# Encoder layer on eight cores: per-token mean squares taken from token-major rows through ScalarE's DMA queue, with a new order of work

**Profile.** One profiled execution on the slowest core, in us unless ns is written; L12 is line 12 of the kernel. 1 busy time (PEld: TensorE's weight loads), 2 busy tenths in 40 slices (PEclk: granted clock), 3 DMA queues, 4 the chain that ended last, 5 costly groups with the idle time before them and its releaser, 6 DMA issues.

```text
span 1207.8 us, 28755 instructions; the slowest of 8 cores (1198.8 to 1207.8 us)
## 1 busy us (share of the span) xinstructions
PE 1144.2 (95%) x9548; PEld 550.7 (46%) x9548; DVE 853.7 (71%) x1610; ACT 689.7 (57%) x1029; POOL 276.2 (23%) x410
## 2 busy tenths in 40 slices
PE   2799999999999999999999999999999999999985
PEld 0444444444444444444444444444444444444442
DVE  4534767858576785867678586777858677785877
ACT  3435565756466575646657564565756556574654
POOL 4101121312112131221213122121222212122225
PEclk9999999999999999999999999999999999999998
DMA  9983325224343523435352343525234352522424
GB/s 212 206 150 89 91 89 159 107 104 113 123 127 116 159 99 123 106 126 127 114 163 102 118 110 123 127 106 165 85 126 109 125 140 106 158 58 88 117 81 175
DMA packets 61488, 148.61 MB, mean 123 GB/s; under 512 B 7456, under 2 KB 40480, under 8 KB 59168
## 3 DMA queue, kind: packets, MB, share of 16 engines
q1 hardware_dynamic: 58752, 138.75, 37.8%
q0 software_dynamic: 2016, 7.87, 4.0%
q10 hardware_dynamic: 576, 0.15, 0.1%
HBM read 85.66 MB, written 33.55 MB: 99 GB/s over the span
## 4 chain that ended last, share of the span: by engine, by line
PE 77%; DVE 9%; issue 6%; DMA 4%; ACT 2%; POOL 1%; DVEq 0%; ACTq 0%; SPq 0%; POOLq 0%
PE ps L432 17%; PE ps L443 15%; PE ps L589 15%; PE ps L544 9%; PE ps L494 8%; PE ps L513 4%; PE ps L524 3%; DMA sb_Wp<-w_in 2%; PE ps L485 2%; DMA sb_XT<-xT 2%; DVE sb_XTOK L968 1%; PE ps L533 1%; PE ps L556 1%; ACT sb_PT L693 1%; DVE sb_PT L860 1%
## 5 line engine op out<-in xcount | busy, mean ns | idle before, releaser
L432 PE MATMUL ps<-sb_XN,sb_Wp 128*128 128x512 bf16 x1152 | 269.1, 379 | 1.4
L443 PE MATMUL ps<-sb_XN,sb_Wp 128*128 128x512 bf16 (+1 forms) x1024 | 232.5, 376 | 2.7 <-ACT sb_TH L677 2.1
L693 ACT ACTIVATE sb_PT<-ps 128x1024 bf16<-128x1024 f32 x188 | 191.6, 1022 | 71.8 <-PE ps L513 71.5
L432 PEld LDWEIGHTS ps<-sb_XN,sb_Wp 128*128 128x128 bf16 x1152 | 106.2, 98 | 133.9 <-issue 20.6
L860 DVE TENSOR_TENSOR sb_PT<-sb_PT,sb_ET 128x1024 bf16<-128x1024 bf16 x192 | 139.6, 754 | 29.3 <-ACT sb_PT L693 29.2
L1037 POOL TENSOR_TENSOR sb_MA<-sb_TO,sb_SGA 128x256 bf16<-128x256 f32 x128 | 90.3, 706 | 301.5 <-DVE sb_TO L874 295.2
L743 ACT ACTIVATE sb_TH<-sb_XTOK 128x1024 bf16<-128x1024 f32 x60 | 63.3, 1055 | 163.0 <-DVE sb_XTOK L968 129.0
L443 PEld LDWEIGHTS ps<-sb_XN,sb_Wp 128*128 128x128 bf16 x1024 | 95.8, 98 | 113.6 <-issue 12.6
L975 DVE SCALAR_TENSOR_TENSOR sb_XTOK<-sb_XTOK,sb_SS,sb_fgb 128x1024 f32<-128x1024 f32 x60 | 90.7, 1512 | 77.0 <-POOL sb_SS L1046 77.0
L589 PE MATMUL ps<-sb_Wo,sb_MTC 128*128 128x512 bf16 x512 | 131.1, 379 | 0.0
L589 PE MATMUL ps<-sb_Wo,sb_MTA 128*128 128x512 bf16 x496 | 127.5, 379 | 0.8 <-ACT sb_PT L693 0.5
(11 more groups left out here) (101 smaller groups left out, 1446.1 us busy)
## 6 DMA issues: line engine op xcount, KB each, us to landing
sb_R<-sb_HB SPq DMA_DIRECT2D x256, 135.0 KB, 3.3
sb_XT<-xT SPq DMA_DIRECT2D x15, 2048.0 KB, 8.5
sb_XTOK<-xtok SPq DMA_DIRECT2D x60, 512.0 KB, 3.4
y<-sb_XTOK SPq DMA_DIRECT2D x60, 512.0 KB, 2.7
sb_Wp<-w_in POOLq DMA_DIRECT2D x9, 512.0 KB, 28.0
sb_XT<-xT SPq DMA_DIRECT2D x4, 512.0 KB, 8.0
sb_R<-xT SPq DMA_DIRECT2D x1, 2048.0 KB, 17.6
sb_Wo<-w_out POOLq DMA_DIRECT2D x4, 512.0 KB, 24.5
```

Source lines behind the costliest of these rows:

```text
L432: m = t.matmul(P, lhsT=weight(kc, c0, 128), rhs=xn_of(stage[1], kc, x0, 512), start=(kc == 0), stop=(kc == KC - 1))
L443: m = t.matmul(out, lhsT=weight(kc, c0, 128), rhs=x, start=(kc == 0), stop=(kc == KC - 1))
L693: a.activation(out=PT[:, i % 2, kb, :, :], in_=PSA[:, b:b + 2, :], func=AF.Exp, scale=0.125, bias=kbias[:, kcol:kcol + 1] if edge else 0.0 ...
```

**Timings so far.**

- time before, median of 3 runs: 1234.72 us (1208.66, 1234.72 and 1276.88)
- the profiled execution: 1209.44 us
- its span on the slowest core (cores 1198.8 to 1207.8): 1207.8 us
- PE busy: 1144.2 us, 95%
- DVE busy: 853.7 us, 71%
- ACT busy: 689.7 us, 57%
- POOL busy: 276.2 us, 23%
- granted TensorE clock, by core: 0.993 to 0.995
- PE busy in 0 to 20, 20 to 40, 40 to 60 us: 1.61, 11.98, 15.98 us
- PE busy in 200 to 300, 600 to 800, 800 to 1000 us: 99.49, 198.90, 198.97 us
- DMA busy share in 20 to 80 us, in 600 to 800 us: 1.01 to 1.05, 0.39
- moved by DMA: 148.61 MB

**Computes.**

```python
def rms_norm(x, g):
    y = x * lax.rsqrt(mean(x * x, axis=-1) + EPS)
    return y * g

def hybrid_layer(x, ...):                     # x: (B, L, 1024)
    h = rms_norm(x, norm_g)
    proj = h @ w_in                           # 1024 -> 2816
    q, k, v, g_attn, u_conv, g_conv = split(proj)
    attn = windowed_gqa(q, k, v, sink)        # |t-s| <= 128, ALiBi, per-head sink
    conv = silu(layer_norm(depthwise31(glu(u_conv))))
    mix = concat([attn * silu(g_attn), conv * silu(g_conv)])
    return x + mix @ w_out

def trunk(x, ...):
    return rms_norm(hybrid_layer(x, ...), final_g)
```

**Change tried.** From unit 3 on (`BY_ROWS`), the mean squares are taken otherwise. ScalarE's own DMA queue loads the unit's tokens row by row, in four loads of 128 tokens x 1024 channels (`xq`, 512 KB each), into the tile that held the squares. ScalarE squares each load with a sum along the row into a column of `SU` (`sq`, same size as before). GpSimd adds EPS and raises to -0.5 (`rr`), ScalarE's queue writes the 512 values to a row in device memory (`rw`, 2 KB) and reads it back to all 128 partitions (`rd`, 256 KB), and `xn` multiplies by that tile instead of the PSUM bank. `ss` and `rb` are left only for units 0 to 2. The steady tables of PE, ACT, DVE, POOL and SP are new, as are the third blocks of the first tables: `ss` and `sq` of unit 2 stand later there. The channel-major load of unit 2 now waits for weight slice 4, the loads of w_out wait for the shifted copies `R` of unit 1 instead of that x, and GpSimd's diagonal matrices (`dg`) wait for the Newton steps of unit 1.

```diff
@@ -32,43 +32,43 @@
 
 
 PE_ORDER = """
-    rb@4 cv0@0 sc02@6 cv1@1 sc10@6 cv2@5 sb0@0 sc11@6 sb1 cv3@2 k@6 pv00@5 v@4 oa0@2 pv01@5 ob0
-    gl0@1 oa1@2 sc12@6 ob1 tr0@5 gl1@4 gv0@1 gv1@4 pv10@1 pv11@5 oa2@2 sc20@6 ob2 gl2@1 sc21@6 gv2@4
-    sc22@6 tr1@5 ss0@2 gl3@3 sc30@6 gv3@1 pv20@5 sc31@6 sb2 ss1 ga0@4 pv21@1 ss2 ss3 sb3 sc32@6 q0@3
-    ga1@6 tr2@1 q1@7 oa3@2 ob3 pv30@5 q2@4 lnm@0 lnr@1 ga2@6 q3@2 pv31@5 ga3@3 gc0@2 sc00+1@6 gc1@4
-    tr3@5 sc01+1@6 gc2@2 gc3@3
+    cv0@4 rb@2 sc02@0 cv1@5 sc10@6 sc11@0 cv2@4 cv3@5 sb0@0 sb1 oa0@6 ob0 k@1 pv00@7 pv01@4 oa1@2
+    v@6 gl0@1 sc12@6 ob1 gl1@4 sc20@6 tr0@5 pv10@1 gv0@2 gv1@6 oa2@4 ob2 gl2@1 pv11@4 sc21@2 sc22@6
+    gv2@5 gl3@3 sc30@4 sc31@6 sb2 sb3 gv3@1 ga0@2 sc32@6 tr1@0 q0@4 q1@6 pv20@5 oa3@0 pv21@4 ob3
+    pv30@7 ga1@3 lnr@1 lnm@0 q2@5 ga2@7 q3@2 pv31@4 tr2@6 ga3@3 gc0@5 gc1@4 sc00+1@0 sc01+1@6 gc2@2
+    tr3@5 gc3@3
 """
 ACT_ORDER = """
-    gct3-1 ex01 ya0 ex02 yb0 ya1 ex10 yb1 ex11 ya2 yb2 ya3 ke yb3 ve sq0 gt0 oq0 mt0 ex12 gt1 oq1
-    sq1 ex20 oq2 ex21 ex22 gt2 mt1 sq2 gt3 ex30 ex31 sq3 ex32 gat0 gat1 mt2 qe0 qe1 oq3 qe2 ta0 gat2
-    qe3 ta1 gat3 gct0 ex00+1 ta2 gct1 mt3 ta3 gct2
+    ex01 ya0 ex02 yb0 ya1 yb1 ex10 ex11 gct3-1 xq0 ya2 yb2 ke sq0 xq1 oq0 ve ya3 yb3 ex12 gt0 oq1
+    gt1 ex20 mt0 sq1 xq2 oq2 ex21 gt2 ex22 sq2 xq3 ex30 gt3 ex31 ex32 qe0 gat0 mt1 sq3 gat1 qe1 oq3
+    ta0 rw ta1 qe2 mt2 qe3 gat2 rd gat3 gct0 ta2 ex00+1 gct1 mt3 gct2 ta3
 """
 DVE_ORDER = """
-    xn0 y3-1 gcd2-1 xn1 xn2 gcd3-1 xn3 mu01 mu02 mu10 pd00 mu11 od0 pd01 of0 mu12 od1 gu0 pd10 of1
-    gu1 pd11 od2 of2 mu20 gu2 mu21 mu22 pd20 gu3 mu30 mu31 pd21 va vb gad0 mu32 vc vd gad1 pd30 od3
-    td0 td1 y0 gad2 pd31 td2 y1 gcd0 gad3 td3 of3 y2 gcd1 mu00+1 xs+1
+    xn0 gcd2-1 mu01 xn1 y3-1 xn2 gcd3-1 mu02 xn3 od0 mu10 mu11 pd00 pd01 of0 od1 mu12 pd10 gu0 of1
+    gu1 od2 mu20 pd11 gu2 mu21 mu22 va mu30 mu31 gu3 of2 vb mu32 vc vd gad0 pd20 od3 pd21 pd30 td0
+    td1 gad1 y0 td2 pd31 y1 gad2 td3 gad3 gcd0 y2 of3 gcd1 mu00+1 xs+1
 """
 POOL_ORDER = """
-    yp0 z3-1 yp1 ma00 yp2 op0 ma01 op1 ma10 ma11 op2 yp3 ma20 ma21 op3 ma30 z0 ma31 z1 z2
+    yp0 yp1 z3-1 op0 ma00 yp2 ma01 op1 op2 yp3 ma10 ma11 ma20 rr ma21 z0 ma30 ma31 op3 z1 z2
 """
 SP_ORDER = """
-    ldt st0 xl2 st1 xl3 st2 xl0+1 R st3 xl1+1
+    st0 xl2 st1 ldt st2 xl3 R xl0+1 st3 xl1+1
 """
 
 
 PE_FIRST = (
     "ss0@4 ss1 ss2 ss3",
     "rb@3 ss0@4 ss1 ss2 ss3 k@0 v@1 rb+1@6 gl0@2 gv0@5 gl1@7 gv1@0 gl2@1 gv2@2 gl3@5 gv3@3",
-    "k@7 v@0 gl0@1 gv0@2 gl1@5 gv1@3 ss0@4 ss1 gl2@7 gv2@0 ss2 ss3 gl3@1 gv3@2 q0@5 q1@3 q2@6 q3@7 "
-    "ga0@0 ga1@1 ga2@2 ga3@5 gc0@0 gc1@1 gc2@2 gc3@3")
+    "k@7 v@0 gl0@1 gv0@2 gl1@5 gv1@3 gl2@7 gv2@0 gl3@1 gv3@2 q0@5 q1@3 q2@6 q3@7 "
+    "ss0@4 ss1 ga0@0 ss2 ss3 ga1@1 ga2@2 ga3@5 gc0@0 gc1@1 gc2@2 gc3@3")
 ACT_FIRST = (
     "sq0 sq1 sq2 sq3",
     "sq0 sq1 sq2 sq3 ke ve gt0 gt1 gt2 gt3",
-    "sq0 sq1 ke ve et sink gt0 gt1 sq2 sq3 gt2 gt3 qe0 qe1 qe2 qe3 gat0 gat1 gat2 gat3 gct0 gct1 gct2 gct3")
+    "ke ve et sink gt0 gt1 gt2 gt3 sq0 sq1 qe0 qe1 qe2 qe3 sq2 sq3 gat0 gat1 gat2 gat3 gct0 gct1 gct2 gct3")
 DVE_FIRST = (
     "va vb vc vd",
     "xn0 xn1 xn2 xn3 va vb vc vd xs+1 xn0+1 xn1+1 xn2+1 xn3+1 gu0 gu1 gu2 gu3",
-    "et gu0 gu1 gu2 half gu3 va vb vc vd gad0 gad1 gad2 gad3 gcd0 gcd1 gcd2 gcd3")
+    "et gu0 gu1 gu2 half gu3 gad0 va vb gad1 vc vd gad2 gad3 gcd0 gcd1 gcd2 gcd3")
 POOL_FIRST = (
     "w0 w1 w2 w3 w4 w5 w6 w7 w8 w9 dg0 dg1 dg2 dg3 w10 w11 w12 w13",
     "",
...
 OUT_STAGES = ("ha", "oa", "ob", "od", "oq", "op", "of", "st", "xl")
-HALO_STAGES = ("rb", "xn", "k", "ke", "v", "ve", "gl", "gv", "gt", "gu")
+HALO_STAGES = ("xn", "k", "ke", "v", "ve", "gl", "gv", "gt", "gu")
 UNIT_STAGES = ("xs", "q", "qe", "ga", "gat", "gad", "gc", "gct", "gcd", "R")
-PREP_STAGES = ("ldt", "sq", "ss")
+PREP_STAGES = ("ldt", "sq")
+ROW_STAGES = ("xq", "rr", "rw", "rd")
+BY_ROWS = 3
 ROOT_STAGES = ("va", "vb", "vc", "vd")
...
                 x, lo, hi = p + 3, 0, n_win
+            elif kind in ROW_STAGES:
+                x, lo, hi = p + 3, BY_ROWS, n_win
+            elif kind in ("rb", "ss"):
+                x, lo, hi = p + (2 if kind == "rb" else 3), 0, BY_ROWS - 1
             elif kind in ROOT_STAGES:
...
-    xtok_d = din("xtok", [2, 4096, D])
+    xtok_d = din("xtok", [2, SEGT, D])
...
+    row_d = nc.dram_tensor("row", [1, 512], F32, kind="Internal").ap()
...
-        nhalf = sb("nhalf", [128, 1], F32)
+        nhalf = sb("nhalf", [128, 4], F32)
...
         SS = sb("SS", [128, 4], F32)
+        SU = sb("SU", [128, 4], F32)
...
+        XQ = XSQ[:, :, :, :].rearrange("p a b c -> p (a b c)").bitcast(F32)
+        RB = XQ[:, 0:512]
         X0 = PT[:, :, :, :, :].rearrange("p a b c d -> p (a b c d)")[:, 0:KC * 512].rearrange("p (k c) -> p k c", k=KC)
...
         s_sum, s_rs, s_yo = sem("sum"), sem("rs"), sem("yo")
+        s_xq, s_usq, s_ur, s_rw, s_rd, s_xnd = sem("xq"), sem("unit_sq"), sem("unit_root"), sem("row_out"), sem("row_in"), sem("xn_done")
...
             return free[use[stage][0]]
+        def normalised(engine, u):
+            if u < BY_ROWS:
+                released(engine, ("rb", u, ()))
+            else:
+                engine.wait_ge(s_xnd, u - BY_ROWS + 1)
...
-                            released(h, ("rb", 0 if x == 2 else x - 1, ()))
+                            normalised(h, 0 if x == 2 else x - 1)
+                        if x == 2:
+                            h.wait_ge(s_w[4], 16)
                         h.dma_start(out=x_of(x)[:, :, :].rearrange("p k c -> p (k c)"),
...
-                        released(h, ("rb", n_win, ()))
-                    h.dma_start(out=place, in_=xtok_d[n // 32, 128 * (n % 32):128 * (n % 32) + 128, :]).then_inc(loaded, 16)
+                        normalised(h, n_win)
+                    h.dma_start(out=place, in_=xtok_d[n // 32, 128 * (n % 32) + 128:128 * (n % 32) + 256, :]).then_inc(loaded, 16)
                 elif kind == "st":
...
-                    released(t, ("rb", x, ()))
+                    normalised(t, x)
                 for n in first_use.get(stage, ()):
...
                     p = ix[0]
+                    if x >= BY_ROWS:
+                        a.wait_ge(s_xq, 16 * (4 * (x - BY_ROWS) + p + 1))
+                        a.activation(out=XQ, in_=XQ, func=AF.Square, scale=1.0 / 32,
+                                     accum_out=SU[:, p:p + 1]).then_inc(s_usq, 1)
+                        continue
                     if x == 0:
...
                     a.activation(out=XSQ[:, p % 2, :, :], in_=x_of(x)[:, 2 * p:2 * p + 2, :], func=AF.Square).then_inc(s_xsq, 1)
+                elif kind == "xq":
+                    p = ix[0]
+                    if p:
+                        a.wait_ge(s_usq, 4 * (x - BY_ROWS) + p)
+                    elif x == BY_ROWS:
+                        filled(a, ("ss", x - 1, (0,)))
+                    else:
+                        normalised(a, x - 1)
+                    at = 256 + 512 * ((x - 1) % per_seg)
+                    rows = xtok_d[(x - 1) // per_seg, at:at + 512, :].rearrange("(p f) d -> p f d", f=4)
+                    a.dma_start(out=XQ, in_=rows[:, p, :]).then_inc(s_xq, 16)
+                elif kind == "rw":
+                    a.wait_ge(s_ur, 2 * (x - BY_ROWS + 1))
+                    a.dma_start(out=row_d.rearrange("o (p f) -> p (o f)", f=4), in_=SU[:, :]).then_inc(s_rw, 16)
+                elif kind == "rd":
+                    a.wait_ge(s_rw, 16 * (x - BY_ROWS + 1))
+                    a.dma_start(out=RB, in_=row_d.to_broadcast([128, 512])).then_inc(s_rd, 16)
                 elif kind == "ke":
...
                             filled(v, last_proj[x - 1])
-                        filled(v, rb)
-                    P = PS[use[rb][0]]
+                        if x < BY_ROWS:
+                            filled(v, rb)
+                        else:
+                            v.wait_ge(s_xt, 16 * (x - 1))
+                            v.wait_ge(s_rd, 16 * (x - BY_ROWS + 1))
+                    P = PS[use[rb][0]] if x < BY_ROWS else RB
                     for kc in range(2 * ix[0], 2 * ix[0] + 2):
...
                     if ix[0] == 3:
-                        o.then_inc(release(rb), 1)
+                        o.then_inc(release(rb) if x < BY_ROWS else s_xnd, 1)
                     elif x == 0:
...
-                    ln, unit = x >= 0, x + 3 <= n_win
+                    ln, unit = x >= 0, x + 3 < BY_ROWS
                     c = slice(0 if unit else 128, 256 if ln else 128)
...
                             filled(v, ("lnm", x - 1, ()))
-                        if -2 <= x <= n_win - 2:
+                        if -2 <= x < BY_ROWS - 2:
                             filled(v, ("rb", x + 2, ()))
...
                     elif x == 10:
-                        g.wait_ge(s_xt, 16)
+                        g.wait_ge(s_R, 256)
                     if x < 10:
...
                         g.wait_ge(s_const["dww"], 16)
```

(9 more changed lines are left out.)

**Predicted.** TensorE was taken to bound the kernel, busy for all but about 10 us between 200 and 1150 us. From 1209 us, minus 18.4 (matmuls), minus 4 (start), plus 1 (additions, order) gave about 1187 us, 8 times in 10 between 1172 and 1210.

**Effect.** Change in run time: -3.6%.

| | before | after |
|---|---|---|
| median of all runs | 1221.69 us (4 runs) | 1165.68 us (4 runs) |
| profiled execution, and its span on the slowest core | 1209.44 and 1207.8 us | 1161.9 and 1160.4 us |
| ratio of after to before | | 0.9635, 95% interval 0.9618 to 0.9653 |
| PE busy | 1144.2 us | 1108.6 us |
| POOL busy | 276.2 us | 325.6 us |

Some runs of either kernel have one die at a lower granted clock, and the ratio leaves them out: without them before takes about 1208.3 us and after 1164.4. So the change is worth 44 us, about twice the 22 that were forecast.

The account below looks back on a forecast made before the run.

Parts of the forecast that it names:

- the matmuls removed: TensorE, 14 of 17 units: dropping 32 summing and 4 spreading matmuls each saves 18.4 us, by their busy time.
- the start: First units: moving 2 MB of x, output weights and unit 2's squares later gives back 4 us, a guess bounded by TensorE's waits.
- new order effects: Part of a 1 us charge, shared with added token loads, GpSimd operations and ScalarE's DMA issues and waits.
- The way to the other side: ScalarE's six in-order waits stretch, exponentials come late, TensorE idles: 63 us against 22 saved, 1250 us; over 2% slower 0.09.
- The reading that a load lands in about the room that the table gives: ScalarE's queue: a 512 KB token load lands in 3.4 us, about what the table puts between issue and use.

**Why the prediction was right in its direction and half of the size.**

The prediction took 18.4 us for the matmuls removed, 4 us for the start, charged 1 us for the new loads and waits and for all effects of order, and came to 1187 us, 22 below the 1209 before. The kernel took 1165.68 us, ratio 0.9635 (0.9618 to 0.9653), a gain of 44 us, below the range of 1172 to 1210.

**The main cause.** TensorE bounds the kernel, and the change takes work out of it, lets it start earlier, and above all leaves it a denser stream. By runs: undoing the start costs 8.8 us, putting the removed matmuls back as dead work costs 11 us. The other 24 us are what is left, and by the trace most of it is the new order of TensorE's stages, in which the stream changes its tile shape 19 times a window instead of 30, at about 0.10 us a change. The run with the old steady tables put back, 1277.66 us, can't size them, since ScalarE stalls there at the row loads. The trace puts the 24 us in two places. The first window behind the start, window 0, is 9.7 us shorter, where each later window is 2.13 us shorter, so 7.6 us of it are its own. The rest, about 17 us, is spread over the later windows, in which TensorE already had no idle time to lose: it was busy for 99% from 200 to 1090 us in both kernels. There the same work takes less. The 384 score matmuls take 63.7 us of busy time instead of 74.2, the LayerNorm sums 12.9 instead of 18.6, the convolutions 119.2 instead of 121.9.

**What makes the same matmuls cheaper.** The scores use 64 rows of the array, the convolutions and the sums 32 columns, the projections all of it. Each time the stream goes from one such shape to another, it loses about 0.10 us. In the trace of before, eight projection matmuls take 1.73 us from their start to the next stage's where that has the same shape, and 1.83 where it has another; 32 convolution matmuls take 1.74 and 1.84. A lone score stage holds TensorE for 0.32 us, two side by side for 0.53, and the stage ahead of each lone one loses 0.10 us besides. The new order has 11 changes less a window, two by the removed sums and nine by what stands side by side. Nine at 0.10 us are 0.9 us a window, some 14 of the 17 us by estimate. With two score pairs parted again, and nothing else moved, the stream has four changes more a window and the kernel took 1172.19 us, 6.2 us more (ratio 0.9686, interval 0.9672 to 0.9701), where four changes over 16 windows make 6.4 us; the score line went up by 5.1 us to 68.8. That is the cleanest sign that the order pays by itself. The Trainium skill, page TensorEngine Tiling (Array Packing), section Tiling Modes, says that changing the tiling mode, and not just the tile, drains TensorE. The trace agrees, with 0.10 us lost at each change. Not all of the 17 us is shown by a run: two of the four score pairs were parted, and the joined convolutions and sums were only read from the trace, 8.85 us before and 8.40 after for the same stretch.

**The step that failed first** is the charge of 1 us for "new order effects". The prediction read the new tables as a way to make room for the new stages and not as a change to the cost of the old ones. It could have been read from the trace of before: a lone score stage took 0.32 us from its start to the next stage's, where a full-size matmul of 512 columns takes 0.22 (eight take 1.73), and the diff put `sc10@6 sc11@0`, `sc21@2 sc22@6`, `cv2@4 cv3@5` and `sb0@0 sb1` side by side.

**The removed matmuls were sized too high**, 18.4 us against 11. The term took the busy time of small groups, 31 ns a summing matmul and 82 ns a spreading one, as what they hold the engine for. The busy time of a group includes the end of its last matmul, which the next group overlaps. By start-to-start times the two stages took 1.0 us a window, 14 us. With dead matmuls of the same number and size put in their place the kernel took 1176.22 us, 11 us more, 0.8 a window. The dead ones bring four changes of shape a window where the old ones brought two, so this run makes them too dear, if anything.

**The start was sized too low**, 4 us against 8.8, but its mechanism stands. With the old start put back alone the kernel took 1173.48 us. The first convolution begins 7.6 us earlier in this pair of traces; over all of them it begins at 88.9 to 90.0 us in the four kernels with the old start and at 81.9 to 85.2 in the six with the new one, 6 us earlier in the mean. The Newton wait in the first 125 us fell from 8.8 to 5.4 us, the waits for weights from 5.8 to 2.3.

**Window 0** was not in the sum at all. Before, ScalarE stood for x of unit 3 in order to square it, TensorE then waited for ScalarE, and its clock fell. The busy time of the engines in two stretches of before (the third field from the end is PEclk), and two lines of its timeline:

```profile
105.00:110.00 5.00, 2.91 (x15) 1.16 (x13) 0.00 (x0) 2.65 (x4) 0.00 (x0) 0.91 0.21 82
110.00:115.00 5.00, 5.00 (x38) 2.34 (x36) 1.76 (x4) 1.73 (x3) 0.00 (x0) 0.75 0.00 0
```

```profile
107.36 1.06 ACT L648 ACTIVATE sb_XSQ<-sb_XT 128x1024 bf16<-128x1024 f32 x1 [4.29 <-DMA sb_XT<-xT]
109.04 5.30 PE L443 MATMUL ps<-sb_XN,sb_Wp 128*128 128x512 bf16 x16 [2.09 <-ACT sb_TH L677]
```

After a wait of 2.09 us, 16 matmuls take 5.30 us, where 16 take 3.6 at full clock. In the changed kernel the idle time of window 0 is 0.8 us instead of 5.2, so 4.4 us of idle time and 1.7 of the lower clock are 6.1 of its 7.6 us. With the old start put back it is as short (55.65 us). With the old steady tables it is long (66.8 us), but there ScalarE waits 6.9 us for the first row load, so that run does not test this cause.

**The way to the other side was real, and only the tables kept it shut.** The prediction named ScalarE's in-order waits for the loads as the strongest way to a slower kernel, and put it at 1250 us, with 9 in 100 for any time over 2% slower. With the rows in the old tables the kernel took 1278.66 us, 5.8% slower than before; there too the two loads are issued in the same instant. Whether the new order of SyncE alone would cure that kernel was not tried. With the changed kernel's tables and only the 2 MB load of x moved to the head of SyncE's order, as before, it took 1265.59 us. Both loads wait for the end of the normalisation, so they start in the same instant. The first row load then holds ScalarE for 11.2 us from its issue, not 4.2. TensorE waits 78.2 us in all, and in the 6 us behind one of the waits its granted clock was 0.50; from 200 to 400 us it was 0.94 in the mean. The reading that a load lands in about the room that the table gives (3.4 us read, 4.3 measured) was right for the new SyncE order, and it was luck: the prediction did not look at which other transfer starts with it.

**What stays open** is some 3 of the 17 us of the later windows, which the count of shape changes does not reach, and 1.5 of the 7.6 us of window 0. Whether the order could be had without the rows is open too. The attempt, joined scores and convolutions in TensorE's table of the kernel before and nothing else, took 1266.83 us, since PSUM banks 2 and 3 are held by the gate until VectorE's old order gets to it. An order of all engines with the old mean squares was not tried.

**What to carry to other kernels.**

Where TensorE is busy all the time, count the changes between tile shapes in its stream and put stages of one shape side by side. Price a stage by its start and the next stage's start, not by its busy time, and add what the stage ahead of it loses. Before an in-order engine gets a load that it must itself wait for, look which large transfer is released by the same event, and have that one start later. When stages are moved in one engine's table, check who frees the PSUM bank, and where that reader stands in its own order.

**What the runs showed of the hardware.**

- Each change of tile shape in TensorE's stream cost about 0.10 us: 1.83 us instead of 1.73 for eight projection matmuls, 1.84 instead of 1.74 for 32 convolution matmuls. A lone score stage has two such changes, one in the stage ahead of it and one in its own 0.32 us; two side by side take 0.53.
- The busy time of a small group was more than the time it cost: 19.4 us of rows for dead matmuls that made the kernel 11 us slower.
- A 512 KB load from one queue, issued in the same instant as a 2 MB load from another, was ready for its reader after 11.2 us instead of 4.2.
- Short waits are dear twice. Behind a wait of 3.35 us, 64 convolution matmuls took 5.32 us instead of 3.64 at a granted clock of 0.76; behind one of 6.33 us the granted clock was 0.50 over 6 us, which is 1.2 GHz. The Trainium skill, page TensorE: Matmul & The Clock Gate, section What's actually happening, has these two levels, 1.2 and 2.4 GHz, as the idle and the busy state of one clock gate. The records agree with it here.
- The issue of a DMA took ScalarE's queue 0.33 to 0.36 us, six times a window, with no wait of TensorE to show for it.
